# Moving two output gate units and a state-space unit one gate tile earlier, with four more slab places, in a hybrid encoder layer on eight cores

### What is the reference?

```python
h = rmsnorm(x, norm_mix_pre[l])
proj = h @ w_in[l]
(hq, hf, hi, hog, sz, sxbc, sdt, xq, gate_logits) = jnp.split(proj, split_pts, axis=-1)
y_hg = hgrn2_mixer(hq, hf, hi, hog, ...)      # ends: o * jax.nn.silu(og)
y_ssm = mamba2_mixer(sz, sxbc, sdt, ...)      # gated group RMSNorm at the end
y_xa = memory_cross_attention(xq, mem_n, w_mem_kv[l])
gates = jax.nn.sigmoid(gate_logits).reshape(bsz, s, N_BRANCH, D_MODEL)
merged = (gates[:, :, 0] * (y_hg @ w_br_hg[l]) + gates[:, :, 1] * (y_ssm @ w_br_ssm[l])
          + gates[:, :, 2] * (y_xa @ w_br_xa[l]))
x = x + rmsnorm(merged @ w_out[l], norm_mix_post[l])
h = rmsnorm(x, norm_ffn_pre[l])
g, u = jnp.split(h @ w_ffn_up[l], 2, axis=-1)
x = x + rmsnorm((jax.nn.silu(g) * u) @ w_ffn_down[l], norm_ffn_post[l])
```

### What does the change do?

Output gate unit 0 and the transposes of the second state-space half move ahead of gate tile 4, state-space output unit 2 from behind tile 5 to behind tile 4, output gate unit 1 from behind tile 7 to behind tile 5. Several buffers of the feed-forward tail move over values that are dead by then, the load of fpost moves behind x2, and the ring has four more places in the tail: one more freed at vi 0, one no longer given back, two given back later.

```diff
--- before.py
+++ after.py
@@ -94,17 +94,17 @@
     ("A", "f", 1), ("sY", 7), ("hgA", 0), ("hgL", 0), ("B", "q", 1), ("hgB", 0), ("xhi", 0), ("qsilu",), ("hgE", 0), ("own", 0), ("hgC", 0),
     ("A", "f", 2), ("T", "q", 0), ("ownload",), ("own2", 0), ("B", "gate", 0), ("ssmq", 1),
     ("A", "f", 3), ("hgA", 1), ("hgL", 1), ("ssmn", 1), ("hgB", 1), ("hgE", 1), ("own", 1), ("hgC", 1), ("hgS", 0), ("B", "gate", 1), ("xhi", 1),
-    ("gsig", 0), ("gsig", 1),
-    ("A", "f", 4), ("T", "ssm", 1), ("own2", 1), ("B", "og", 0),
-    ("A", "f", 5), ("hgA", 2), ("hgL", 2), ("hgB", 2), ("hgE", 2), ("own", 2), ("hgC", 2), ("hgS", 1), ("B", "brssm", 2), ("merge", "brssm", 2), ("xhi", 2), ("xhi", 3),
+    ("gsig", 0), ("gsig", 1), ("T", "ssm", 1), ("B", "og", 0),
+    ("A", "f", 4), ("own2", 1), ("B", "brssm", 2), ("merge", "brssm", 2),
+    ("A", "f", 5), ("hgA", 2), ("hgL", 2), ("hgB", 2), ("hgE", 2), ("own", 2), ("hgC", 2), ("hgS", 1), ("B", "og", 1), ("xhi", 2), ("xhi", 3),
     ("A", "f", 6), ("own2", 2),
-    ("A", "f", 7), ("hgA", 3), ("hgL", 3), ("hgS", 2), ("B", "og", 1), ("hgB", 3), ("X", 0, 0), ("hgE", 3), ("X", 0, 1), ("X", 0, 2), ("own", 3), ("hgC", 3), ("own2", 3),
+    ("A", "f", 7), ("hgA", 3), ("hgL", 3), ("hgS", 2), ("hgB", 3), ("X", 0, 0), ("hgE", 3), ("X", 0, 1), ("X", 0, 2), ("own", 3), ("hgC", 3), ("own2", 3),
     ("X", 0, 3), ("X", 0, 4), ("ogsilu",), ("X", 0, 5), ("X", 0, 6), ("hgS", 3), ("X", 0, 7), ("B", "vi", 0), ("hgQ", 0), ("hgN", 0),
     ("X", 1, 0), ("X", 1, 1), ("X", 1, 2), ("X", 1, 3), ("X", 1, 4), ("X", 1, 5), ("X", 1, 6), ("X", 1, 7), ("T", "hg", 0),
-    ("B", "vi", 1), ("hgQ", 1), ("hgN", 1), ("B", "brssm", 3), ("B", "brhg", 0), ("T", "hg", 1), ("lastload",), ("merge", "brssm", 3),
+    ("B", "vi", 1), ("hgQ", 1), ("hgN", 1), ("B", "brssm", 3), ("B", "brhg", 0), ("T", "hg", 1), ("merge", "brssm", 3),
     ("B", "brhg", 1), ("B", "brhg", 2), ("B", "brhg", 3), ("T", "xo", 0), ("T", "mg", 0), ("T", "mg", 1),
     ("B", "out", 0), ("B", "out", 1), ("T", "mg", 2), ("T", "mg", 3), ("B", "out", 2), ("B", "out", 3), ("B", "out", 4),
-    ("ux", 0), ("T", "os", 0), ("T", "os", 1), ("x2",), ("ux", 1), ("upo",), ("T", "h2", 0), ("uxe",),
+    ("ux", 0), ("T", "os", 0), ("T", "os", 1), ("x2",), ("lastload",), ("ux", 1), ("upo",), ("T", "h2", 0), ("uxe",),
 ]
 for _c in range(UPC):
     STEPS.append(("B", "up", _c))
@@ -219,6 +219,7 @@
          (None, ("X", 1, 3), (("V", 4),)),
          (None, ("X", 1, 5), (("V", 8),)),
          (None, ("X", 1, 7), (("V", 12), ("AT", 4))),
+         (LAST_SLAB["vi", 0], None, (("ACTS", 16),)),
          (LAST_SLAB["vi", 1], None, (("KI", 0), ("KI", 4)))]
 
 
@@ -234,8 +235,7 @@
     MORE_AT += _places
 RAW_SLOTS = RAW_RING + len(MORE_AT) + 1
 
-TAIL_FIRST = {("G", 8): slabs_before(("B", "up", 0)), ("G", 0): slabs_before(("B", "up", 1)),
-              ("G", 4): slabs_before(("B", "up", 1))}
+TAIL_FIRST = {("G", 0): slabs_before(("B", "up", 4)), ("G", 4): slabs_before(("B", "down", 1))}
 LENT_UNTIL = {RAW_RING + _i: TAIL_FIRST[_place] for _i, _place in enumerate(MORE_AT) if _place in TAIL_FIRST}
 SLOT, SLOT_BEFORE, SLOT_USE = [], [], []
 _free, _last, _uses, _new = list(range(RAW_RING)) + [RAW_SLOTS - 1], {}, {}, RAW_RING
@@ -378,7 +378,7 @@
         og = r("og", [OWN, D])
         zg = r("zg", [P, INNER])
         z, gate01 = zg[0:OWN, :], zg[OWN:P, :]
-        y_tok, fpost_bc, post_bc = zg[0:OWN, 0:D], zg[0:OWN, 0:D], zg[0:OWN, D:2 * D]
+        y_tok, fpost_bc, post_bc = zg[0:OWN, 0:D], zg[0:OWN, D:2 * D], zg[0:OWN, D:2 * D]
         x_tok = q_tok
         seg = r("seg", [P, T])
         C_AT = (r.at - base) / KB
@@ -442,23 +442,19 @@
             w_lo.append(Region(at, at + 4)(f"w_lo{i}", [P, SLAB], F32R))
         assert len(raw) == RAW_SLOTS
 
-        r = Region(ACTS + 12, ACTS + 20)
-        x2 = r("x2", [OWN, D])
-        mg_st = r("mg_st", [P, KT, OWN])
-        h2_st = r("h2_st", [P, KT, OWN])
-        r = Region(G_AT, G_AT + 8)
-        act_st = r("act_st", [P, FT, OWN])
+        x2 = x_tok
+        mg_st = Region(ACTS + 12, ACTS + 14)("mg_st", [P, KT, OWN])
+        r = Region(ACTS + 14, ACTS + 16)
         a_sig = [r(f"a_sig{i}", [OWN, 256]) for i in range(2)]
-        r = Region(G_AT + 8, G_AT + 12)
-        a_up = [r(f"a_up{i}", [OWN, 512]) for i in range(2)]
-        up_x = a_up[1]
+        h2_st = Region(C_AT + 2.125, C_AT + 4.125)("h2_st", [P, KT, OWN])
+        act_st = Region(G_AT, G_AT + 8)("act_st", [P, FT, OWN])
+        a_up = [zg[0:OWN, 512 * i:512 * i + 512] for i in range(2)]
+        dn, up_x = zg[0:OWN, 0:D], a_up[1]
         row_junk = Region(OWN_AT, OWN_AT + 2)("row_junk", [OWN, 512])
         r = Region(OWN_AT, AT_AT - 2)
         a_tok = [r(f"a_tok{i}", [OWN, 256]) for i in range(2)]
         wo = r("wo", [OWN, D])
-        r = Region(Y_AT, Y_AT + 8)
-        dn = r("dn", [OWN, D])
-        o_row = r("o_row", [OWN, D])
+        o_row = Region(Y_AT + 4, Y_AT + 8)("o_row", [OWN, D])
 
         bank = [ctx.enter_context(nc.psum_tensor(f"bank{b}", [P, 512], F32)) for b in range(8)]
         sems = {}
@@ -1198,7 +1194,7 @@
                 act.dma_start(post_bc, post_in.to_broadcast([OWN, D])).then_inc(sem("post_in"), 16)
 
             def last_load():
-                wait_small(act, ("T", "hg", 1))
+                act.wait_ge(sem("x2"), 2)
                 act.dma_start(fpost_bc, fpost_in.to_broadcast([OWN, D])).then_inc(sem("fpost_in"), 16)
 
             def ssm_squares(b):
...
```

More of the change, by code:

```diff
@@ L1399, in up_unit @@
                     dve.wait_ge(sem("up_0"), 1)
-                add_halves(u, a_up[c % 2][:]).then_inc(sem("b_evac"), 1)
+                add_halves(u, a_up[c % 2]).then_inc(sem("b_evac"), 1)
                 if c == 0:
@@ L1404, in up_unit @@
                     dve.wait_ge(sem("row_rs"), 1)
-                    STT(a_up[0][:], a_up[0][:], row_rs[:, 0:1], up_x[:], ALU.mult, ALU.add).then_inc(sem("up_0"), 1)
+                    STT(a_up[0], a_up[0], row_rs[:, 0:1], up_x, ALU.mult, ALU.add).then_inc(sem("up_0"), 1)
                 if c:
@@ L1410, in up_residual @@
                 u = UNIT["ux", 0]
-                add_halves(u, up_x[:]).then_inc(sem("b_evac"), 1)
+                add_halves(u, up_x).then_inc(sem("b_evac"), 1)
             def up_gate(c):
```

### What did one profiled run look like?

One profiled execution on the slowest core, in us unless ns is written; L12 is line 12 of the kernel. 1 busy time (PEld: TensorE's weight loads), 2 busy tenths in 40 slices (PEclk: granted clock), 3 DMA queues, 4 the chain that ended last, 5 costly groups with the idle time before them and its releaser, 6 DMA issues.

```text
span 506.0 us, 6999 instructions; the slowest of 8 cores (503.4 to 506.0 us)
## 1 busy us (share of the span) xinstructions
PE 485.0 (96%) x2560; PEld 304.5 (60%) x2560; DVE 275.4 (54%) x500; ACT 217.2 (43%) x374; POOL 79.4 (16%) x53
## 2 busy tenths in 40 slices
PE   6999999999999999999999999999999999999993
PEld 3585556666766576587764665656868863333341
DVE  2775587458864552985447737585650125633311
ACT  3643465225223723773223235965744432442311
POOL 2041112213211130320301322113000000000000
PEclk9999999999999999999999999999999999999998
DMA  7999678775558665354769995999699979999993
GB/s 185 343 337 294 209 244 244 256 237 170 184 198 281 214 206 194 96 169 126 251 228 287 330 337 165 275 359 335 262 301 344 352 243 304 327 345 338 312 339 120
DMA packets 39730, 130.78 MB, mean 258 GB/s; under 512 B 4305, under 2 KB 8657, under 8 KB 39442
## 3 DMA queue, kind: packets, MB, share of 16 engines
q1 hardware_dynamic: 35008, 125.36, 75.6%
q10 hardware_dynamic: 4690, 4.99, 3.3%
HBM read 130.07 MB, written 0.26 MB: 258 GB/s over the span
## 4 chain that ended last, share of the span: by engine, by line
PE 84%; DMA 7%; DVE 3%; ACT 3%; issue 1%; SPq 1%; DVEq 0%; ACTq 0%
PE bank L616 34%; PE bank L705 33%; DMA raw<-in_stream 7%; PE bank L629 4%; PE bank L713 2%; PE bank L818 2%; PE bank L839 2%; PE bank L873 1%; PE bank L856 1%; PE bank L829 1%; PE bank L832 1%; PE bank L841 1%; PE bank L779 1%; DVE cv L1305 1%; PE bank L683 1%
## 5 line engine op out<-in xcount | busy, mean ns | idle before, releaser
L584 POOL TENSOR_TENSOR w_lo<-raw,w_hi 128x1024 fp32r<-128x1024 f32 x31 | 76.5, 2469 | 270.1 <-ACT w_hi L914 270.1
L616 PE MATMUL bank<-h_hi,w_hi 128*128 128x512 f32 (+1 forms) x264 | 105.3, 399 | 1.4 <-issue 1.4
L616 PE MATMUL bank<-h_lo,w_hi 128*128 128x512 f32 (+1 forms) x264 | 101.5, 384 | 0.0
L616 PE MATMUL bank<-h_hi,w_lo 128*128 128x512 f32 (+1 forms) x264 | 101.5, 384 | 0.0
L982 ACT ACTIVATE btmp<-bank 64x512 f32<-64x512 f32 (+1 forms) x52 | 29.9, 583 | 116.0 <-PE bank L705 115.4
L705 PE MATMUL bank<-raw,own_st 128*64 128x512 f32 (+1 forms) x288 | 73.0, 598 | 1.0 <-DMA raw<-in_stream 1.0
L1305 DVE SCALAR_TENSOR_TENSOR cv<-xpad,cols,cv 128x512 f32<-128x512 f32 x72 | 68.2, 947 | 2.5
L616 PEld LDWEIGHTS bank<-h_hi,w_hi 128*128 128x128 f32 x264 | 49.6, 188 | 27.9 <-issue 17.8
L616 PEld LDWEIGHTS bank<-h_hi,w_lo 128*128 128x128 f32 x264 | 49.6, 188 | 10.1
L616 PEld LDWEIGHTS bank<-h_lo,w_hi 128*128 128x128 f32 x264 | 49.7, 188 | 9.3 <-issue 0.5
L1303 DVE TENSOR_SCALAR cv<-xpad,cols 128x512 f32<-128x512 f32 x24 | 15.3, 638 | 65.2 <-ACT xpad L946 59.9
(11 more groups left out here) (268 smaller groups left out, 564.2 us busy)
## 6 DMA issues: line engine op xcount, KB each, us to landing
raw<-in_stream SPq DMA_DIRECT2D x234, 512.0 KB, 9.8
h_tok<-in_x SPq DMA_DIRECT2D x4, 512.0 KB, 9.6
xt<-in_x ACTq DMA_DIRECT2D x4, 512.0 KB, 8.9
memT<-in_memT ACTq DMA_DIRECT2D x1, 1024.0 KB, 9.7
mem<-in_mem ACTq DMA_DIRECT2D x1, 1024.0 KB, 8.4
q_tok<-in_x_own ACTq DMA_DIRECT2D x1, 256.0 KB, 8.8
zg<-in_post ACTq DMA_DIRECT2D x1, 256.0 KB, 10.4
zg<-in_fpost ACTq DMA_DIRECT2D x1, 256.0 KB, 8.7
```

The costliest lines, as they stand in the source:

```text
L584: g.tensor_tensor(w_lo[SLOT[n]][:], raw[SLOT[n]][:], w_hi[ORDER[n] % HI_RING][:].bitcast(F32), ALU.subtract).then_inc(sem("lo_pool"), 1)
L616: last = mm(bank[use % 2][:, c], l[:, w], rr[:, k, c], start=k == 0 and j == 0, stop=k == KT - 1 and j == 2)
```

### How fast was the old version?

| what | value |
|---|---|
| time, median of 3 runs | 510.34 us (509.74 to 510.84) |
| profiled execution: its time, its span | 508.06 us, 506.0 us |
| TensorE busy | 485.0 us (96%) |
| VectorE, ScalarE, GpSimd busy | 275.4, 217.2, 79.4 us |
| DMA busy share, 320 to 345, 345 to 370, 370 to 395, 395 to 420, 420 to 490 us | 1.00, 0.83, 0.98, 0.88, 0.99 to 1.00 |
| granted TensorE clock, 0 to 490 us | 1.00 |
| after 420 us, weight loads and matmuls of L705 waited for stream slabs | 4.6 and 1.9 us |

### Faster or slower?

Change in run time: +0.96%.

| | before | after |
|---|---|---|
| time, median | 510.59 us | 515.49 us |
| ratio, with 95% interval | | 1.0096 (1.0072 to 1.0120) |
| profiled execution: its time, its span | 508.06, 506.0 us | 515.69, 513.6 us |
| TensorE busy, GpSimd busy | 485.0, 79.4 us | 487.3, 80.1 us |
| granted clock, mean of 320 to 345 us | 1.00 | 0.93 |

The change costs 4.9 us, 1%; I had forecast 2.4 us and a range that ended at 515.3. In some executions one die falls to a lower clock whatever the kernel; the ratios here leave those out, the medians of this table do not, and where a trace has such a die, only the cores of the other are read. The profiled execution of before was itself 2.5 us quicker than this median, so the two traces differ by more (7.6 us) than the kernels do.

A forecast was written before the change was run, and what follows sets the result against it. TensorE was taken to bound the kernel, busy 485 of 506 us. From 510.3 us, +5.7 for tile 4, -3.0 for the end and -0.3 for the last head pair gave 512.7 us, range 509.8 to 515.3.

The forecast's parts named there:

- The late split: Ahead of gate tile 4: w_lo ready only at 340.76 us, so TensorE stands still some 5.8 us.
- The wait of 0.5 us for the group norm: At the transposes before output gate unit 0: TensorE arrives at 330.34 us, waits for VectorE's group norm until 330.79.
- Later splits: After tile 4: splits covered by brssm unit 2 and the moved output gate unit 1; no further loss counted.
- the last head pair: VectorE chain of the last head pair: no longer waits for output gate unit 1, a gain of 0.3 us.
- The 3 us back at the end: Down projection: four more slab places and a late TensorE give the stream time, a gain of 3.0 us.
- 5.7 us for tile 4 a tile late: Gate tile 4: by 340.87 us TensorE used to have it done, so it is one tile late, +5.7 us.

### Why was the prediction right in its direction and too small in its size?

**The main cause.** The kernel got slower because gate tile 4's weights were split too late. ScalarE splits only what lies within six slabs of the unit it has just evacuated; with the four slabs of output gate unit 0 ahead of tile 4, that was no longer so after gate unit 0. TensorE stood still 5.34 us ahead of tile 4 and then ran it in 7.25 us instead of 5.7 at a lower granted clock. With the new order and all new buffers kept, and only the splits of tiles 4 and 5 made in time, the kernel took 0.9975 (0.9954 to 0.9997) of the time before, against 1.0096 (1.0072 to 1.0120) as changed: 6.2 us between them.

**The late split: right.** I had taken tile 5's old chain for tile 4: w_hi at 337.27, w_lo until 340.76, a gap of 5.8 us. The profile after has w_hi at 336.55, the end of w_lo at 340.03 and a gap of 5.34 us on core 0. The wait of 0.5 us for the group norm did not show: in that trace the norm was done at 330.07 us, 0.7 us earlier than before, and TensorE came to the transposes at 330.49. That the early place of output gate unit 0 is not in itself the cause was shown by putting the unit back behind tile 4: tile 5's split then came late, TensorE waited 1.97 us for it, and the kernel took 1.0037 of the time before.

**The clock: a term left out.** I let TensorE resume at full speed. The granted clock was 0.79 from 340 to 348 us, and tile 4 took 1.6 us more. With 21 matmuls put into the gap, whose results nobody uses, it was 1.00 and the tile took 5.69 us. The kernel's time in that one execution (514.81 us) doesn't tell whether all of the 1.6 us reach the end. The Trainium skill's page "TensorE: Matmul & The Clock Gate" (section "What's actually happening") says that the array's clock is gated down when the engine was not busy of late and released by activity; these traces agree.

**Later splits and the last head pair: right.** I had expected brssm unit 2 and the moved output gate unit 1 to cover the later splits, and the last head pair to gain 0.3 us. No further gap came ahead of tiles 5, 6 and 7, and the wait in the X products fell from 0.6 to 0.4 us. On the two slowest cores the X products ended 6.1 us later: 5.3 and 1.6, less the 0.5 us gap that tile 5 used to have and about 0.2 here.

**The 3 us back at the end: the step that failed.** I had counted that four more slab places, with TensorE late, would give the stream the lead that the down projection lacked. But from the end of the X products to the landing of the last slab seven kernels take 90.8 to 92.0 us: 90.8 before and 91.0 after, with the end of the X products 6.7 us apart (means over the cores), and 91.1 with the new places in the old order. Two things explain it. The first is an in-order wait. In the old and in the new list alike, slab 180 is the first whose place is freed by the last X product, SyncE issues in order, and so nothing behind it can start sooner, however many places there are. The DMA runs dry there in both kernels (before, to 0 GB/s between 407 and 408 us; after, to 12 and 0 between 413 and 414 us, in the row below, whose 40 columns of 0.35 us begin at 404 us). The second is the rate of the DMA. Behind that wait 54 slabs of 512 KB are left, 28.3 MB, which in 91 us is 311 GB/s, the dry start included; from 420 to 490 us the DMA is busy all the time (share 1.00), at 328 GB/s before and after alike, and the share of 0.99 to 1.00 was there to be read in the profile before. A stream that starts from the same slab and runs at its own rate has no use for a place more, and a late TensorE gives it no lead, because it waits for that same TensorE.

How far this is shown: that the places don't bring 3 us is (in the old order they gave 1.0011 of the time before, 0.9966 to 1.0056, so 1.7 us at the most). That the wait at slab 180 erases the lead is read from the list, from the dry stretch and from two traces. With both splits in time the stream was two slabs ahead of the kernel before at 395 us (330 to 333 GB/s from 345 us on, against 307 to 311) and less than one at 420 us. With one place moved ahead of that wait, so that 53 slabs are left behind it, the last slab landed 89.9 us behind the X products on cores 0 to 3, against 91.5 us in the kernel after, one execution each; the time, 1.0103 (1.0058 to 1.0148), neither shows nor excludes that gain.

The GB/s row of the DMA view of the kernel after, 404 to 418 us:

```profile
GB/s 351 351 351 269 398 363 222 152 152 105 176 246 328 328 187 94 59 23 59 105 164 316 269 304 176 70 35 12 0 82 176 351 374 316 211 129 375 187 257 211
```

**The sum.** Forecast: 5.7 us for tile 4 a tile late, less 3.0 for the end and 0.3 for the last head pair, 2.4. Measured: 4.9. Found: some 6.2 us for the late splits with their clock, and minus 1.3 us (minus 2.3 to minus 0.2) for all the rest of the change, from the kernel with the splits in time. What of the rest brings that, the gap of 0.5 us ahead of tile 5 that is gone, the earlier output gate units or the places, was not taken apart.

### What carries over to other kernels?

When work is moved between engines' in-order lists, ask not only whether its operands are there but what looks ahead by a count: a lookahead of six slabs was enough for one order and missed the next tile when four slabs came in between. A gap on TensorE can cost more than its length: here a slower stretch behind it added 1.6 us to 5.3. Before counting on a deeper prefetch, find the last point where the stream waits in order for the consumer: where the stream is limited by bandwidth from there on, as here, expect nothing from more places.
